# Feed-forward-in by seven half-size products in place of eight, with GpSimd making every low part of the weight blocks

## The chip, the cores and the metric

The kernel runs on one core of a Trainium2 chip. The metric is the device time of one execution in microseconds; before the change the median of three runs is 1623.85 us (1623.75 to 1624.42). TensorE multiplies (PE in the profile, its weight loads PEld), VectorE (DVE) and ScalarE (ACT) work on rows, GpSimd (POOL) here only splits weights and adds squares, and SyncE (SP) issues the DMAs.

## The reference

Two trunk layers over 512 latent and 128 context tokens of width 1024 (640 columns in all, kept transposed: features on partitions, tokens along the free axis). A layer is

```
mods = silu(cond) @ w_ada + b_ada          # shift1, scale1, gate1, shift2, scale2, gate2
h  = rms_norm(x) * (1 + scale1) + shift1
x  = x + gate1 * mixers(h @ w_in) @ w_out  # pooling, neighbourhood attention, gated linear attention
h2 = rms_norm(x) * (1 + scale2) + shift2
hg, hu = split(h2 @ w_ffn_in)              # 1024 -> 2 x 2816
x  = x + gate2 * ((silu(hg) * hu) @ w_ffn_out)
```

Latent and context tokens have their own conditioning, so every modulation exists twice. The change concerns `h2 @ w_ffn_in` alone: 22 pairs of 128 output columns, one of hg and one of hu, in each layer.

## The kernel before

Every matrix product is made in two-part precision. A weight tile (128 x 1024: eight K blocks of 128 rows by 128 output columns) is loaded to `w_raw`; ScalarE copies it to the rounded `w_hi` (`high`, L643), GpSimd subtracts to get `w_lo` (`low`, L572; in the mixers VectorE does, L997). The rows have a high and a low part too (`h_hi`, `h_lo`; `y_hi`, `y_lo`), and the product is hi x hi + hi x lo + lo x hi. One tile is therefore 8 K blocks x 3 products x 2 column halves of 320 = 48 matmuls (L1451; the first tiles L1416). `w_raw`, `w_hi`, `w_lo` and the PSUM accumulators `acc` have two buffers, by the tile's parity.

The feed-forward runs in three chunks of 8, 8 and 6 pairs. In a chunk TensorE makes the pairs (gate tile, up tile), then the eight output tiles, whose K runs over the chunk's hidden rows. Normalisation is applied after the product: VectorE multiplies a gate tile by `rstd` out of PSUM (L1332), ScalarE makes silu, VectorE takes the up tile (L1337) and multiplies (L1342), ScalarE writes the high part `y_hi` (L847), VectorE the low part `y_lo` (L1348). The `shift2` term enters as two extra columns of `h`, whence 322 columns in the second half.

VectorE also computes 56 rows of modulations that are needed late (`late_mods`, L1308): a row of `w_ada` (512 KB, double-buffered in `mod_w`) is multiplied by the two conditioning rows, two products with a sum per row, and a bias is added (L882). In layer 0 each pair has two rows, and every second output tile of the first chunk one; layer 1 has eight more. After an output tile VectorE adds it to `x` (`update`, L1291).

Each engine works through its own list in the order in which the program is written, and waits on counting semaphores: an instruction that waits holds all behind it on its engine. SP's queue is such a list too: a weight tile's load waits until its buffer's low part was made, a row's load until the row two before it was used.

## Time and profile before

| what | value |
|---|---|
| median of three runs | 1623.85 us (1623.75 to 1624.42) |
| profiled execution, first to last instruction | 1622.4 us |
| TensorE busy | 1569.7 us (97%), 12104 matmuls |
| VectorE, ScalarE, GpSimd busy | 1035.9, 596.2, 421.5 us |
| feed-forward of layer 0 and layer 1 | from about 373 to 840 and 1153 to 1622 us |
| granted TensorE clock, mean | 0.992 |

The profiled execution's span is 1.45 us below the median; what lies around the span isn't in the profile, and that is all that the profile says of this execution's own time. Matmuls are pipelined, so one that is listed with 0.31 us follows the last by less; a stretch of the chain divided by its count gives the rate.

### The profile page before, as it was taken

Reading aid. Unit: us, or ns where it says so; the run is one execution under the profiler, and the core shown is the slowest. Engines: PE = TensorE matmul, PEld = TensorE weight load, DVE = VectorE, ACT = ScalarE, POOL = GpSimd, SP = SyncE. Lnnn points to the kernel's source line nnn. Section 1 sums busy time; section 2 is a strip of 40 time slices with the busy share of each in tenths; the row PEclk is TensorE's granted clock in tenths of the full one; section 3 lists DMA queues with packets and bytes.
Section 4 is the critical chain, followed back from the end, with each engine's and each line's share of the span. In section 5 each row is a group of like instructions: output and inputs, shape, how many; then the busy total and the mean of one; then the engine's idle time right before and its main releaser. Section 6 shows DMA issues by size and latency. Waiting matters only on the chain.

```text
span 1622.4 us, 29271 instructions
## 1 busy us (share of the span) xinstructions
PE 1569.7 (97%) x12104; PEld 1507.0 (93%) x12104; DVE 1035.9 (64%) x1875; ACT 596.2 (37%) x1099; POOL 421.5 (26%) x174
## 2 busy tenths in 40 slices
PE   4989999899999999999999999999999999999999
PEld 3878888899999999999988898879999999999998
DVE  4665888688885688338787778786777323331432
ACT  4382655443221122112346665544422112221221
POOL 0000000063433443333350000005443333333332
PEclk9899999999999999999999999999999999999999
DMA  9246322124443345234232122212233222222222
GB/s 352 86 144 227 125 75 73 55 66 156 145 139 117 124 149 155 78 120 146 94 117 66 29 92 92 76 52 65 93 115 117 78 65 78 78 71 73 78 65 104
DMA packets 55867, 171.49 MB, mean 106 GB/s; under 512 B 6496, under 2 KB 15968, under 8 KB 55520
## 3 DMA queue, kind: packets, MB, share of 16 engines
q1 hardware_dynamic: 55776, 170.27, 32.2%
q8 instruction: 58, 0.95, 0.2%
q14 instruction: 33, 0.27, 0.1%
HBM read 166.44 MB, written 3.80 MB: 105 GB/s over the span
## 4 chain that ended last, share of the span: by engine, by line
PE 86%; DVE 7%; ACT 4%; issue 1%; DMA 1%; SPq 0%; DVEq 0%; PEldq 0%; ACTq 0%
PE acc L1451 61%; PE acc L1434 10%; PE acc L1416 5%; PE banks_OX L1635 1%; PE banks_OX L1701 1%; PE bank_S L1603 1%; PE bank_P L1620 1%; PE bank_S L1647 1%; ACT prob L759 1%; PE acc L1620 1%; PE acc L1470 1%; DVE w_lo L997 1%; DVE h_lo L890 0%; ACT kk L707 0%; ACT cond_rows L707 0%
## 5 line engine op out<-in xcount | busy, mean ns | idle before, releaser
L572 POOL TENSOR_TENSOR w_lo<-w_raw,w_hi 128x1024 fp32r<-128x1024 f32 (+1 forms) x149 | 387.3, 2599 | 1184.9 <-ACT w_hi L643 1184.9
L643 ACT ACTIVATE w_hi<-w_raw 128x1024 fp32r<-128x1024 f32 (+2 forms) x193 | 199.3, 1033 | 654.5 <-PE acc L1451 596.0
L1451 PE MATMUL acc<-h_hi,w_hi 128*128 128x320 f32 (+1 forms) x1456 | 335.3, 312 | 0.0
L1451 PE MATMUL acc<-h_lo,w_hi 128*128 128x320 f32 (+1 forms) x1456 | 334.8, 311 | 0.0
L1451 PEld LDWEIGHTS acc<-h_hi,w_hi 128*128 128x128 f32 x1456 | 246.3, 189 | 1.4 <-issue 0.9
L1451 PEld LDWEIGHTS acc<-h_lo,w_hi 128*128 128x128 f32 x1456 | 245.9, 189 | 0.0
L1451 PE MATMUL acc<-h_hi,w_lo 128*128 128x320 f32 (+1 forms) x1456 | 230.3, 310 | 0.0
L1451 PEld LDWEIGHTS acc<-h_hi,w_lo 128*128 128x128 f32 x1456 | 219.7, 189 | 0.0
L1291 DVE SCALAR_TENSOR_TENSOR x<-acc,mods,x 128x320 f32<-128x320 f32 (+2 forms) x192 | 72.6, 434 | 222.2 <-PE acc L1451 200.7
L1451 PE MATMUL acc<-y_hi,w_hi 128*128 128x320 f32 x808 | 183.8, 309 | 0.0
L1451 PE MATMUL acc<-y_lo,w_hi 128*128 128x320 f32 x808 | 183.8, 309 | 0.0
L1434 PE MATMUL acc<-h_hi,w_hi 128*128 128x322 f32 (+1 forms) x512 | 165.2, 323 | 2.1 <-DVE w_lo L997 1.9
L1434 PE MATMUL acc<-h_lo,w_hi 128*128 128x322 f32 (+1 forms) x512 | 161.8, 316 | 0.3 <-PE bank_P L1373 0.3
L1434 PE MATMUL acc<-h_hi,w_lo 128*128 128x322 f32 (+1 forms) x512 | 161.0, 314 | 0.0
L1308 DVE SCALAR_TENSOR_TENSOR mod_w<-mod_w,cond_rows 128x1024 f32<-128x1024 f32 x56 | 136.4, 2435 | 1.9
L1451 PEld LDWEIGHTS acc<-y_hi,w_hi 128*128 128x128 f32 x808 | 135.1, 188 | 0.0
L1451 PEld LDWEIGHTS acc<-y_lo,w_hi 128*128 128x128 f32 x808 | 135.1, 188 | 0.0
L1451 PE MATMUL acc<-y_hi,w_lo 128*128 128x320 f32 x808 | 127.2, 309 | 0.0
L1342 DVE SCALAR_TENSOR_TENSOR tmp<-tmp,shift_cols 128x512 f32<-128x512 f32 x88 | 122.4, 1432 | 1.6
L1451 PEld LDWEIGHTS acc<-y_hi,w_lo 128*128 128x128 f32 x808 | 120.7, 188 | 0.0
L1434 PEld LDWEIGHTS acc<-h_hi,w_hi 128*128 128x128 f32 x512 | 97.5, 190 | 5.4 <-DVE w_lo L997 2.5
L1337 DVE TENSOR_TENSOR tmp<-acc,rstd 128x640 f32<-128x640 f32 x44 | 36.3, 825 | 100.6 <-PE acc L1451 99.8
(261 smaller groups left out, 2192.8 us busy)
## 6 DMA issues: line engine op xcount, KB each, us to landing
w_raw<-in_w SPq DMA_DIRECT2D x174, 512.0 KB, 3.5
mod_w<-in_w_ada SPq DMA_DIRECT2D x56, 512.0 KB, 4.4
w_gm<-in_w_ada SPq DMA_DIRECT2D x24, 512.0 KB, 5.9
bias<-in_bias SPq DMA_DIRECT2D x24, 384.0 KB, 4.2
w_ada<-in_w_ada SPq DMA_DIRECT2D x16, 512.0 KB, 13.1
w_raw<-in_w SPq DMA_DIRECT2D x16, 384.0 KB, 3.1
x<-in_x SPq DMA_DIRECT2D x4, 640.0 KB, 9.3
out_x<-x SPq DMA_DIRECT2D x8, 320.0 KB, 3.9
```

Source lines behind the costliest of these rows:

```text
L572: pool.tensor_tensor(w_lo[p][:, 0:n], raw[p][:, 0:n], w_hi[p][:, 0:n].bitcast(F32), ALU.subtract).then_inc(lo_made[p], 1)
L643: act.activation(w_hi[p][:, 0:n], raw[p][:, 0:n], ACT.Copy).then_inc(hi_made[p], 1)
L759: act.activation(prob[:, e, 0:w], neg_s[:, e, 0:w], ACT.Exp, bias=stat(0, n, e), scale=-1.0, accum_out=stat(1, n, e)).then_inc(prob_made, 1)
L997: dve.tensor_tensor(w_lo[p][:, 0:n], raw[p][:, 0:n], w_hi[p][:, 0:n].bitcast(F32), ALU.subtract).then_inc(lo_made[p], 1)
L1291: ins = dve.scalar_tensor_tensor(out=xs, in0=acc[p][:, half, first:last], scalar=mods[:, l * NMOD + gates + m, s:s + 1], in1=xs, op0=ALU.m ...
L1308: dve.scalar_tensor_tensor(out=to, in0=mod_w[p][:], scalar=1.0, in1=cond_rows[:, s, :], op0=ALU.mult, op1=ALU.mult, accum_out=mods[:, row, ...
L1337: dve.tensor_tensor(two(tmp[:, 1, 0:T]), acc_all(1), two(rstd[:]), ALU.mult)
L1342: ins = dve.scalar_tensor_tensor(out=tmp[:, 1, cols], in0=tmp[:, 1, cols], scalar=shift_cols[:, 1, s:s + 1], in1=tmp[:, 0, cols], op0=ALU. ...
L1416: mm = pe.matmul(acc[slot][:, j % 2, 0:m.shape[-1]], w[:, k * P:(k + 1) * P], m, start=start and n < 2, stop=stop and n >= 6 * kts - 2 and ...
L1434: mm = pe.matmul(acc[slot][:, half, 0:m.shape[-1]], w[p][:, k * P:(k + 1) * P], m, start=at % n == 0, stop=at % n == n - 1)
L1451: mm = pe.matmul(acc[p][:, half, 0:m.shape[-1]], w[:, k * P:(k + 1) * P], m, start=w is w_hi[p] and k == 0 and part is hi, stop=w is w_lo[ ...
L1620: mm = pe.transpose(head_p[e][:, i * P:(i + 1) * P], prob[:, e, i * P:(i + 1) * P], ident)
```

## The change

Four pairs of a layer stay as they were. The 18 others become units. A unit has a 2 x 2 block matrix of weights (A11, A12: gate columns by first and second half of K; A21, A22: up columns) and a 2 x 2 block matrix of rows (b11, b12: first half of K by first and second half of the columns; b21, b22). The four quarter results C11 to C22 come from seven block products instead of eight, in Winograd's form: the weight sums S1 = A21 + A22, S2 = S1 - A11, S3 = A11 - A21, S4 = A12 - S2, and the row combinations t1 = b12 - b11, t2 = b22 - t1, t3 = b22 - b12, t4 = b21 - t2. A block is 4 K blocks x 3 products on 320 columns = 12 matmuls, a unit 84 where a pair had 96. The rows must be complete before they are combined, so once a layer `x` is scaled by gain and `rstd`, shifted (ScalarE), and seven combinations with their high and low parts are made, during the plain pairs and the first unit.

TensorE's order in a unit u is A11(u), S1(u), A22(u-1), S2(u), A12(u), S4(u), S3(u). PSUM is used in place: A11's product is copied out by ScalarE (`copy1`), S2's is accumulated onto it, copied (`copy2`), S3's accumulated onto that; VectorE adds copies to the banks to make C11, C12 and C22 and multiplies silu by up half by half. The seven weight operands are made high by ScalarE and low by GpSimd in half tiles of 512 columns; the two buffers of `w_hi` and `w_lo` serve as four slots, so a block's high waits for the block four before it. The four sums are made by VectorE one unit ahead. The chunks are now 8, 7 and 7 pairs. The modulation rows are moved: in layer 0 one in each of the last two plain pairs and one per unit, two per output tile in chunk 0, two and one by turns in chunk 1; in layer 1 one in each of the first four units and four more in output tiles. Weights of units are loaded in pairs of tiles into `w_raw` and two new buffers `w_unit`.

The core of the diff:

```diff
-FF_CHUNKS = (8, 8, 6)
+FF_CHUNKS = (8, 7, 7)
+PLAIN = 4
...
+def blocks_of(c):
+    out, n = [], CHUNK_UNITS[c]
+    for i in range(n):
+        out += [(i, "A11"), (i, "S1")] + ([(i - 1, "A22")] if i else []) + [(i, k) for k in ("S2", "A12", "S4", "S3")]
+    return out + [(n - 1, "A22")]
+BLOCKS = [blocks_of(c) for c in range(len(FF_CHUNKS))]
+def block_slot(c, b):
+    last = len(BLOCKS[c]) - 1
+    return {last - 2: 2, last - 1: 3, last: 2}.get(b, b % ROUND)
...
+        for c, n in enumerate(CHUNK_UNITS):
+            if c == 0:
+                for j in range(PLAIN):
+                    take((l, "plain", j), int(l == 0 and j >= 2))
+            for i in range(n):
+                take((l, "unit", FIRST_OF[c] + i), int(l == 0 or c == 0))
+            for m in range(KT):
+                take((l, "out", c, m), ((2, 2 - m % 2, 0)[c] if l == 0 else 2 * int(c == 0 and m < 2)))
...
+                    if i >= 2:
+                        sp.wait_ge(plain_low, lows_made(l, c, i - 2, "A22"))
+                        sp.wait_ge(sum_low, lows_made(l, c, i - 2, "S3"))
...
+                    for m in range(KT):
+                        if m + 2 < KT:
+                            load(start + m + 2)
+                        if m + 1 < KT:
+                            load_mods("out", c, m + 1)
...
+                    for b, (i, kind) in enumerate(BLOCKS[c]):
+                        if b == len(BLOCKS[c]) - 1:
+                            low(start)
+                        pool.wait_ge(block_hi, blocks_done(l, c, b))
+                        pool.tensor_tensor(in_slot(w_lo, c, b), weight(unit_pair(c, i), kind), in_slot(w_hi, c, b).bitcast(F32),
+                                           ALU.subtract).then_inc(plain_low if kind[0] == "A" else sum_low, 1)
...
+                def block_high(c, b):
+                    i, kind = BLOCKS[c][b]
+                    pair_ = unit_pair(c, i)
+                    if kind[0] == "A":
+                        act.wait_ge(unit_in[pair_], 32 * pair_loads(l, c, i))
+                    else:
+                        act.wait_ge(unit_sums, sums_made(l, c, i, kind))
+                    earlier = slot_before(c, b)
+                    if earlier is None:
+                        p = block_slot(c, b) // 2
+                        act.wait_ge(tile_done[p], 1 + slot_uses(l, OUT_AT[c] + p))
+                    else:
+                        act.wait_ge(block_done, blocks_done(l, c, earlier))
+                    act.activation(in_slot(w_hi, c, b), weight(pair_, kind), ACT.Copy).then_inc(block_hi, 1)
...
+                def unit_high_rows(c, i):
+                    u = FIRST_OF[c] + i
+                    j = PLAIN + u
+                    act.wait_ge(hid_made, l * NHID + j + 1)
+                    row = y_hi[:, hid_row(j), :]
+                    act.activation(row[:, 0:HALF], bank_a(u), ACT.Copy)
+                    act.activation(row[:, HALF:T], bank_c(u), ACT.Copy).then_inc(hid_hi, 1)
...
+                    highs_after(-1)
+                    if c == 0:
+                        combo_high("b22")
+                        combo_high("t3")
+                    for b, (i, kind) in enumerate(blocks):
+                        u = FIRST_OF[c] + i
+                        n = l * NUNIT + u
+                        act.wait_ge(block_done, blocks_done(l, c, b))
+                        if kind == "A11":
+                            act.wait_ge(c11_made, n)
+                            act.activation(copy1[:], bank_a(u), ACT.Copy).then_inc(copy1_made, 1)
+                        if kind == "S1":
+                            if u >= 2:
+                                act.wait_ge(c22_made, n - 1)
+                            act.activation(copy5[u % 2][:], bank_c(u), ACT.Copy).then_inc(copy5_made, 1)
+                        if kind == "S2":
+                            act.wait_ge(c12_made, n)
+                            act.activation(copy2[:], bank_a(u), ACT.Copy).then_inc(copy2_made, 1)
+                            if i:
+                                unit_high_rows(c, i - 1)
+                        if kind == "S4":
+                            act.wait_ge(c11_made, n + 1)
+                            act.activation(tmp[:, 0, 0:HALF], bank_b(u), ACT.Silu).then_inc(half_silu, 1)
+                        if kind == "S3":
+                            act.wait_ge(c12_made, n + 1)
+                            act.activation(bank_c(u), bank_c(u), ACT.Silu).then_inc(half_silu, 1)
+                        if b == len(blocks) - 4:
+                            out_high(c, 0)
+                        highs_after(b)
+                        if c == 0 and b == 0:
+                            combo_high("t4")
...
-                        for s, to in enumerate((products, mod_w[p][:])):
-                            if s:
-                                dve.wait_ge(mod_used, 2 * r + 1)
+                        for s in range(2):
+                            dve.wait_ge(mod_used, 2 * r + s)
                             dve.scalar_tensor_tensor(
-                                out=to, in0=mod_w[p][:], scalar=1.0, in1=cond_rows[:, s, :], op0=ALU.mult, op1=ALU.mult,
+                                out=products, in0=mod_w[p][:], scalar=1.0, in1=cond_rows[:, s, :], op0=ALU.mult, op1=ALU.mult,
...
+                def weight_sum(c, i, kind):
+                    if i >= CHUNK_UNITS[c]:
+                        return
+                    pair_ = unit_pair(c, i)
+                    dve.wait_ge(unit_in[pair_], 32 * pair_loads(l, c, i))
+                    one, two_, op = {"S1": ("A21", "A22", ALU.add), "S2": ("S1", "A11", ALU.subtract),
+                                     "S4": ("A12", "S2", ALU.subtract), "S3": ("A11", "A21", ALU.subtract)}[kind]
+                    if kind != "S3" and i:
+                        dve.wait_ge(sum_low, lows_made(l, c, i - 1, kind))
+                    if kind != "S1":
+                        dve.wait_ge(unit_sums, sums_made(l, c, i, kind) - 1)
+                    dve.tensor_tensor(weight(pair_, kind), weight(pair_, one), weight(pair_, two_), op).then_inc(unit_sums, 1)
...
+                for c, start in enumerate(OUT_AT):
+                    for i in range(CHUNK_UNITS[c]):
+                        if i:
+                            take_c22(c, i - 1)
+                        if i:
+                            second_half(c, i - 1)
+                        if c == i == 0:
+                            combo_low("b22")
+                            combo_low("t3")
+                        late_mods("unit", FIRST_OF[c] + i)
+                        weight_sum(c, i + 1, "S1")
+                        if i:
+                            first_half(c, i - 1)
+                        weight_sum(c, i + 1, "S2")
+                        if i:
+                            unit_low_rows(c, i - 1)
+                        if c == i == 0:
+                            combo_low("t4")
+                        take_c11(c, i)
+                        take_c12(c, i)
+                        weight_sum(c, i + 1, "S4")
+                        weight_sum(c, i + 1, "S3")
+                    last = CHUNK_UNITS[c] - 1
+                    take_c22(c, last)
+                    second_half(c, last)
+                    first_half(c, last)
+                    unit_low_rows(c, last)
+                    if c == len(OUT_AT) - 1 and l + 1 < DEPTH:
                         dve.memset(squares, D * EPS / P).then_inc(sum_zeroed, 1)
                         gains(l + 1, 0, 0, KT)
                     for m in range(KT):
-                        update(start + 2 * n + m, m, GATE2)
-                        if c < len(FF_CHUNKS) - 1:
-                            late_mods(start + 2 * n + m)
+                        update(start + m, m, GATE2)
+                        late_mods("out", c, m)
...
+                    w_h, w_l = in_slot(w_hi, c, b), in_slot(w_lo, c, b)
+                    c_h, c_l = combo[COMBO_OF[kind]]
+                    for k in range(HALF_K):
+                        for w, part in ((w_h, c_h), (w_h, c_l), (w_l, c_h)):
+                            first_, last_ = k == 0 and w is w_h and part is c_h, k == HALF_K - 1 and w is w_l
+                            mm = pe.matmul(to, w[:, k * P:(k + 1) * P], part[:, k, :], start=opens and first_, stop=last_,
+                                           skip_group_check=not opens)
+                    mm.then_inc(block_done, 1)
```

VectorE, one pair of layer 0 before, with its two modulation rows (`acc0` the gate tile, `acc1` the up tile):

```order
L1332 TENSOR_TENSOR tmp<-acc0,rstd 128x640 [waits hid_made,tile_done0]
L1333 COPY shift_cols<-acc0 128x2
L1308 SCALAR_TENSOR_TENSOR banks_OX,mods<-mod_w0,cond_rows 128x1024 [waits mod_in0,rows_made]
L1308 SCALAR_TENSOR_TENSOR mod_w0,mods<-mod_w0,cond_rows 128x1024 [waits mod_used]
L1308 SCALAR_TENSOR_TENSOR banks_OX,mods<-mod_w1,cond_rows 128x1024 [waits mod_in1]
L1308 SCALAR_TENSOR_TENSOR mod_w1,mods<-mod_w1,cond_rows 128x1024 [waits mod_used]
L882 TENSOR_TENSOR mods<-mods,b_ada 128x2 [waits mod_used]
L882 TENSOR_TENSOR mods<-mods,b_ada 128x2
L1337 TENSOR_TENSOR tmp<-acc1,rstd 128x640 [waits hid_lo,tile_done1,dve_step]
L1338 COPY shift_cols<-acc1 128x2
L1342 SCALAR_TENSOR_TENSOR tmp<-tmp,shift_cols 128x512 [waits silu_made,acc_free1]
L1342 SCALAR_TENSOR_TENSOR tmp<-tmp,shift_cols 128x128
```

VectorE now, one unit of layer 0 (i = 2 of chunk 0; `bank_S`, `bank_P` and `acc1` hold the quarter results, `w_raw` and `w_unit` the two pairs of weight buffers), from its modulation row on; ahead of these rows stand two on PSUM, C22 and the second half product of the unit before:

```order
L1597 SCALAR_TENSOR_TENSOR banks_OX,mods<-mod_w0,cond_rows 128x1024 [waits mod_used,mod_in0,rows_made]
L1597 SCALAR_TENSOR_TENSOR banks_OX,mods<-mod_w0,cond_rows 128x1024 [waits mod_used]
L1172 TENSOR_TENSOR mods<-mods,b_ada 128x2 [waits mod_used]
L1665 TENSOR_TENSOR w_S1<-w_unit1 128x512 [waits sum_low,unit_in0,dve_step]
L1688 TENSOR_TENSOR bank_P<-bank_P,tmp 128x320 [waits block_done]
L1665 TENSOR_TENSOR w_S2<-w_S1,w_unit0 128x512 [waits unit_sums,sum_low,unit_in0]
L1696 TENSOR_TENSOR y_lo<-bank_P,y_hi 128x320 [waits hid_hi]
L1697 TENSOR_TENSOR y_lo<-acc1,y_hi 128x320
L1704 TENSOR_TENSOR acc0<-acc0,copy1 128x320 [waits copy1_made,block_done]
L1711 TENSOR_TENSOR acc1<-acc1,copy2 128x320 [waits copy2_made,block_done]
L1665 TENSOR_TENSOR w_S4<-w_unit0,w_S2 128x512 [waits unit_sums,sum_low,unit_in0]
L1665 TENSOR_TENSOR w_unit1<-w_unit0,w_unit1 128x512 [waits unit_sums,unit_in0]
```

Before, the row products stood between the two tiles of a pair; now the next unit's sum S1 and the first half product (L1688), on which ScalarE waits, stand behind them.

ScalarE, one pair before:

```order
L643 ACTIVATE w_hi0<-w_raw0 128x1024 [waits tile_done0,raw_in0]
L843 ACTIVATE tmp<-tmp,shift_cols 128x512 [waits acc_free0]
L843 ACTIVATE tmp<-tmp,shift_cols 128x128
L643 ACTIVATE w_hi1<-w_raw1 128x1024 [waits tile_done1,raw_in1]
L847 ACTIVATE y_hi<-tmp 128x640 [waits hid_made]
```

ScalarE now, one unit of chunk 1, from the end of its A11 on (L1033 are the highs of blocks, L1116, L1120 and L1123 the three PSUM copies, L1047 and L1048 the high rows of the unit before, L1128 the silu of the first half):

```order
L1116 ACTIVATE copy1<-bank_S 128x320 [waits c11_made,block_done]
L1033 ACTIVATE w_hi1<-w_unit0 128x512 [waits block_done,unit_in0]
L1120 ACTIVATE copy5_0<-acc1 128x320 [waits c22_made,block_done]
L1033 ACTIVATE w_hi0<-w_S4 128x512 [waits block_done,unit_sums]
L1033 ACTIVATE w_hi0<-w_unit1 128x512 [waits block_done,unit_sums]
L1123 ACTIVATE copy2<-bank_S 128x320 [waits c12_made,block_done]
L1047 ACTIVATE y_hi<-bank_P 128x320 [waits hid_made]
L1048 ACTIVATE y_hi<-acc1 128x320
L1033 ACTIVATE w_hi1<-w_raw0 128x512 [waits block_done,unit_in1]
L1033 ACTIVATE w_hi1<-w_S1 128x512 [waits block_done,unit_sums]
L1128 ACTIVATE tmp<-acc0 128x320 [waits c11_made,block_done]
L1033 ACTIVATE w_hi0<-w_unit1 128x512 [waits block_done,unit_in0]
```

The highs of the next unit's first blocks (the two L1033 behind L1048) now stand behind the high rows, which wait for VectorE's first half product by `hid_made`.

SP, output tiles of chunk 0 in layer 0 before (`in_w` is a weight tile, `in_w_ada` a modulation row):

```order
L527 DMA mod_w1<-in_w_ada 128x1024 [waits mod_used]
L465 DMA w_raw1<-in_w 128x1024 [waits lo_made1]
L527 DMA mod_w0<-in_w_ada 128x1024 [waits mod_used]
L465 DMA w_raw0<-in_w 128x1024 [waits lo_made0]
L465 DMA w_raw1<-in_w 128x1024 [waits lo_made1]
L527 DMA mod_w1<-in_w_ada 128x1024 [waits mod_used]
L465 DMA w_raw0<-in_w 128x1024 [waits lo_made0]
```

and now:

```order
L595 DMA w_raw1<-in_w 128x1024 [waits lo_made1]
L657 DMA mod_w0<-in_w_ada 128x1024 [waits mod_used]
L657 DMA mod_w1<-in_w_ada 128x1024 [waits mod_used]
L595 DMA w_raw0<-in_w 128x1024 [waits lo_made0]
L657 DMA mod_w0<-in_w_ada 128x1024 [waits mod_used]
L657 DMA mod_w1<-in_w_ada 128x1024 [waits mod_used]
L595 DMA w_raw1<-in_w 128x1024 [waits lo_made1]
```

Each weight tile's load now has two rows' loads ahead of it, each of which waits until the row two before it was used.

## Rows read from the trace of the kernel before

**Rows 1.** The page: busy time (part 1), chain by engine, line (part 4).

```profile
PE 1569.7 (97%) x12104; PEld 1507.0 (93%) x12104; DVE 1035.9 (64%) x1875; ACT 596.2 (37%) x1099; POOL 421.5 (26%) x174
...
PE 86%; DVE 7%; ACT 4%; issue 1%; DMA 1%; SPq 0%; DVEq 0%; PEldq 0%; ACTq 0%
PE acc L1451 61%; PE acc L1434 10%; PE acc L1416 5%; PE banks_OX L1635 1%; PE banks_OX L1701 1%; PE bank_S L1603 1%; PE bank_P L1620 1%; PE bank_S L1647 1%; ACT prob L759 1%; PE acc L1620 1%; PE acc L1470 1%; DVE w_lo L997 1%; DVE h_lo L890 0%; ACT kk L707 0%; ACT cond_rows L707 0%
```

**Rows 2.** Chain in order of time: start us, us, what.

```profile
229.13 4.75 PE acc L1434 x32
...
376.62 106.79 PE acc L1451 x720
```

**Rows 3.** Feed-forward stretches: length; busy PE, PEld, DVE, ACT, POOL; clock; DMA share, GB/s.

```profile
377.00:485.00 108.00, 108.00 (x730) 108.00 (x729) 93.42 (x132) 29.79 (x40) 41.34 (x16) 1.00 0.46 143
...
1270.00:1433.00 163.00, 163.00 (x1104) 163.00 (x1104) 50.32 (x75) 36.81 (x46) 57.47 (x23) 1.00 0.24 74
```

**Rows 4.** GpSimd in order of time: start us, us, instruction, [idle before].

```profile
406.33 3.08 POOL L572 TENSOR_TENSOR w_lo<-w_raw,w_hi 128x1024 fp32r<-128x1024 f32 x1 [4.72 <-ACT w_hi L643]
413.45 2.39 POOL L572 TENSOR_TENSOR w_lo<-w_raw,w_hi 128x1024 fp32r<-128x1024 f32 x1 [4.04 <-ACT w_hi L643]
...
796.90 1.84 POOL L572 TENSOR_TENSOR w_lo<-w_raw,w_hi 128x768 fp32r<-128x768 f32 x1 [4.38 <-ACT w_hi L643]
```

**Rows 5.** VectorE in order of time, same columns.

```profile
329.25 1.53 DVE L893 TENSOR_TENSOR h_lo<-mods,h_hi 128x2 fp32r<-128x2 f32 x1
...
405.13 0.82 DVE L1332 TENSOR_TENSOR tmp<-acc,rstd 128x640 f32<-128x640 f32 x1 [1.08 <-PE acc L1451]
...
405.94 1.22 DVE L1308 SCALAR_TENSOR_TENSOR banks_OX<-mod_w,cond_rows 128x1024 f32<-128x1024 f32 x1
...
407.25 3.23 DVE L1308 SCALAR_TENSOR_TENSOR mod_w<-mod_w,cond_rows 128x1024 f32<-128x1024 f32 x1
...
413.27 0.82 DVE L1337 TENSOR_TENSOR tmp<-acc,rstd 128x640 f32<-128x640 f32 x1
```

**Rows 6.** VectorE by form: busy us, mean ns of one, idle before.

```profile
L997 DVE TENSOR_TENSOR w_lo<-w_raw,w_hi 128x512 fp32r<-128x512 f32 x4 | 2.7, 687 | 0.0
...
L959 DVE SCALAR_TENSOR_TENSOR tmp<-bank_P,tmp 128x320 f32<-128x320 f32 x4 | 1.9, 481 | 0.0
```

**Rows 7.** ScalarE by form.

```profile
L847 ACT ACTIVATE y_hi<-tmp 128x640 fp32r<-128x640 f32 x44 | 32.5, 739 | 138.5 <-DVE tmp L1342 138.5
...
L643 ACT ACTIVATE w_hi<-w_raw 128x512 fp32r<-128x512 f32 x4 | 2.5, 628 | 6.0 <-PE acc L1451 6.0
...
L653 ACT ACTIVATE root<-bank_P 128x320 f32<-128x320 f32 x4 | 1.8, 438 | 0.4
```

**Rows 8.** TensorE in order of time: the first matmuls of the next tile.

```profile
404.93 0.45 PE L1451 MATMUL acc<-h_hi,w_hi 128*128 128x320 f32 x2
```

**Rows 9.** VectorE in order of time, first out tile of chunk 0.

```profile
490.73 1.13 DVE L1291 SCALAR_TENSOR_TENSOR x<-acc,mods,x 128x320 f32<-128x320 f32 x3 [1.24 <-PE acc L1416]
491.78 1.22 DVE L1308 SCALAR_TENSOR_TENSOR banks_OX<-mod_w,cond_rows 128x1024 f32<-128x1024 f32 x1
...
493.10 3.24 DVE L1308 SCALAR_TENSOR_TENSOR mod_w<-mod_w,cond_rows 128x1024 f32<-128x1024 f32 x1
...
496.38 0.16 DVE L882 TENSOR_TENSOR mods<-mods,b_ada 128x2 f32<-128x2 f32 x1
```

**Rows 10.** The page: DMA issues (part 6), KB each, us to landing.

```profile
w_raw<-in_w SPq DMA_DIRECT2D x174, 512.0 KB, 3.5
mod_w<-in_w_ada SPq DMA_DIRECT2D x56, 512.0 KB, 4.4
```

**Rows 11.** Stretches of layer 0's mixers, columns as in rows 3.

```profile
288.00:292.00 4.00, 2.31 (x18) 1.74 (x20) 3.85 (x17) 0.83 (x4) 0.00 (x0) 0.93 0.00 0
292.00:294.00 2.00, 2.00 (x14) 1.67 (x12) 1.96 (x5) 0.00 (x0) 0.00 (x0) 0.50 0.00 0
305.00:316.00 11.00, 8.80 (x65) 7.54 (x63) 8.59 (x18) 5.99 (x10) 0.00 (x0) 1.00 0.07 15
```

520 lines of the change are left out of this document (393 added, 127 removed).

## The prediction, made before the changed kernel was run

> **What bounds the kernel now.** I read the page's busy shares and chain first: TensorE is busy for 97% of the span and holds 86% of the chain, 61 points of it at line L1451, the loop that both feed-forward products run in [rows 1]. The chain in order of time then shows the feed-forward without a gap: 720 matmuls in 106.79 us, 148.3 ns each [rows 2]. So 96 matmuls of a tile pair take 14.2 us, and a matmul left out there is worth 0.148 us as long as nothing else becomes late. Next, the stretches: from 377 to 485 us VectorE is busy 93 of 108 us and GpSimd 41; in layer 1, where no modulation rows are left, VectorE is busy 50 of 163 [rows 3]. The room beside TensorE is large in layer 1 and small in layer 0.
>
> What the busy times hide is in the timelines of GpSimd and VectorE. A low part of 1024 elements takes GpSimd 2.39 us alone, but 3.08 when it starts at 406.33, while VectorE is inside a product of two SBUF operands (405.94, 1.22 us); that product lets go at about 407.02, 2.39 before GpSimd ends at 409.41. VectorE's next such product starts at 407.25 and takes 3.23 instead of 1.22: it ends 1.07 after GpSimd does [rows 4, 5]. So an operation of VectorE with both operands in SBUF and one of GpSimd exclude each other for the whole of each, and take turns; even one on two columns took 1.53 us. An operation with one operand in PSUM is free of it (413.27: 0.82 us, inside GpSimd's 413.45 low part, itself 2.39) [rows 4, 5].
>
> **What it removes.** 36 units (18 pairs, two layers) of 84 instead of 96 matmuls: 432 x 0.148 = 64 us. The order within a block (two with the high weights, one with the low, into one half) already stands at L1434, where 32 take 4.75 us [rows 2], the same 148 ns, so the new order costs nothing. Floor of a unit: 84 x 0.148 = 12.4 us, a block 1.78.
>
> **What a unit adds.** GpSimd's undisturbed low parts take 2.39 us for 1024 columns and 1.84 for 768 [rows 4], thus 2.15 ns an element and 0.19 fixed: 1.29 us for 512, seven of them 9.0 us. VectorE gets four weight sums on SBUF operands (0.69 each; the product of 1024 columns excludes for 1.07, so I take half, 0.53, for 512 columns) and seven operations on 320 PSUM columns (0.48) [rows 6]. In 22 of the 36 units (18 in layer 0, four in layer 1) one modulation row stands between them: two products of 1.31 us from start to start, 1.07 exclusive, and a two-column add. ScalarE: seven highs of 0.63, seven passes over 320 columns of 0.44 [rows 7], 7.5 us of 12.4.
>
> Units without a row: exclusive time 9.0 + 4 x 0.53 = 11.2, under 12.4, and VectorE's own 4 x 0.6 + 7 x 0.48 = 5.8 leaves room for its waits: 12.4 us, full gain, 14 times.
>
> Units with a row: exclusive time 9.0 + 2.1 + 2.1 + 0.1 = 13.4, already 1.0 above the floor. The order on VectorE makes it worse. Take zero as the moment when TensorE begins unit u (blocks end at 1.8, 3.6, 5.3, 7.1, 8.9, 10.7, 12.4), a consumer starting 0.2 behind TensorE [rows 5, 8]. VectorE's sum S4 ends at 0.0, held up by the low part of S1; then they take turns: low A22 to 1.25, sum S3 to 1.8, low S2 to 3.1 (VectorE meanwhile takes C22 and the second half product, both PSUM), first row product to 4.1, low A12 to 5.4, second row product to 6.5, low S4 to 7.8, the add, low S3 to 9.15, sum S1 of unit u+1 to 9.7, first half product to 10.2. Only on that does ScalarE go on, in order, with the two rows of unit u-1, the high of A11 of u+1 (11.6) and GpSimd with its low part (12.9): TensorE, through at 12.4, waits 0.5. VectorE's sum S4 of u+1 then ends 13.5 after the last one, so it falls behind; carried on by the same rules the next two units take 13.7 and 14.75. I take 14.2, 1.8 above the floor: 22 x 1.8 = +39 us. Bounds: the exclusion alone, +1.0 (22 us); every one of seven two-operand operations waiting a whole low part, 2.4 + 2.8 + 3.4 + 7 x 1.29 = 17.6, +5, which TensorE's own waits for GpSimd make unlikely beyond +3 (66 us); 0 if VectorE's waits all fell into idle time.
>
> The Trainium skill, "Advanced Engine Details and Errata", section Mode Summary, says that GpSimd shares VectorE's second SBUF port and blocks with two-port ("2p") Vector instructions; read by its table those are double-speed single-operand ones, so read narrowly the sums and row products, none of them of that kind, would be free. Rows 5 show the opposite for products of two operands; by that reading all units would cost 12.4, as in rival B.
>
> **First unit of a layer.** Behind the four plain pairs ScalarE must write y_hi (0.74), the highs of S2 and A12 (0.63 each), those of b22 and t3 (1280 columns, an estimate of 1.3 each from the 0.74 for 640), and only then copy1 (0.44), for which TensorE's third block waits: 5.0 us [rows 7]. That chain begins with the plain pair's product, about 2.0 behind its last tile (0.2, then the 0.82 of L1332 and a column copy [rows 5], then about as long for the product on 640 columns), so 7.0 against the 3.55 of two blocks: 3.4 us of waiting. VectorE comes late to that tile by the row sums, lows and weight sums that now stand ahead of it: after tile 6 some 6.7 us of them plus two or three low parts, against 7.1 us of the tile, about 3 us. Bounds 3 and 9, I take 6: 2 x 6 = +12.
>
> **Out stage of layer 0.** Chunk 0 gets two modulation rows per tile instead of one in two. A tile of 48 matmuls lasts 48 x 0.148 = 7.1; the row of before, with one low part in it, takes VectorE from 491.78 to 496.38, 4.6 us [rows 9]. Update 1.05 + 4.6 + a second row 2.6 + add 0.2 = 8.5. Update 7, for which S1 of the next chunk waits, ends at 7.3 + 7 x 8.5 + four sums and their waits for low parts 3.5 + 1.05 = 71.4, while TensorE wants it at 8 x 7.1 + 1.8 = 58.6: +13. The queue of SP adds to it: the load of tile m+3 stands behind the loads of rows of m+1, which wait for VectorE's use of rows two back, and a row lands 4.4 us and a weight tile 3.5 us after issue [rows 10], so part of the wait falls on tiles 4 to 7. Bounds 0 (low parts in gaps) to 20. Chunk 1, 1.5 rows a tile of 6.2 us: even tiles 8.2, odd ones 5.5, update 7 at 60 against 51; with half of the low parts beside the updates, +6 (0 to 9).
>
> **Small terms.** At each of six chunk ends the first out tile's high and low part (2.1 to 2.4 us) start when the last unit's A12 is done and have the 3.55 us of two blocks; +0.3 each, +2 in all. The same weight tiles are loaded as before; the memset of att and the w_lr load, moved, lie beside idle time of VectorE and SP: 0, up to 1 if that idle time is gone. Clock: granted 1.00 in the feed-forward, and 1.00 from 305 to 316 where TensorE is busy 8.8 of 11 us; but after a stretch busy 2.31 of 4 us it was 0.50, the lower of its two levels (1.2 GHz), for 2 us at least [rows 11]. The longer waits here (first units, both out stages, about five places) would each cost 1 to 2 us: +4, 0 to 15.
>
> **Sum.** -64 + 39 + 12 + 13 + 6 + 2 + 4 = +12 on a profiled span of 1622.4; the median of the runs, 1623.85, is 1.45 above that span. 1623.85 + 12 = 1636.
>
> **Rivals.** (A) The exclusion holds but VectorE's order costs no more: units with a row at 13.4 (+22), first units +6, out stages +8, rest +3: -64 + 39 = -25, 1599. For it: my turn-taking is strict, and GpSimd may run ahead by up to four blocks; against: rows 9 show a plain row already 2.0 late with far less GpSimd work. It decides in layer 0's units: below 14.2 us each they win, above they lose. This is the side opposite to my forecast. (B) No exclusion that matters, TensorE bound throughout: -64 + 3 to 12, about 1570. For it: VectorE's busy sum in a row unit is 5.8 + 2.6 = 8.4 of 12.4; against: rows 5. (C) Slower still: each wait in row units also drops the clock. The Trainium skill, "TensorE: Matmul & The Clock Gate", section HAM oscillation, tells of kernels whose engine falls to half rate in every gap between bursts. Rows 11 show both a drop and, at 80% busy, none. If a third of the 18 later row units lost 1.5 us so and the out stages were at their upper ends (+10): 1636 + 9 + 15 = 1660. (D) That the blocks run at another rate than 148 ns since each third matmul changes weights: against it stands L1434; nothing for it, no price worth keeping.
>
> **Chances.** Forecast (1622 to 1650) 0.45, A 0.25, B 0.12, C 0.18. The forecast's own range crosses no change, which a measurement of this kernel tells only beyond 0.2%, 3.2 us: slower 0.55, same 0.08, faster 0.37. To hold eight in ten the range leaves out most of B and the tail of C: 1582 to 1668.
>
> **What would show it.** Units of layer 1, chunks 1 and 2, at 12.4 us, and those of layer 0 at 13.5 to 14.8; VectorE's row products at 2.3 to 2.6 us instead of 1.22 in units; waits of TensorE's third block on copy1 at the first unit; S1 of the first unit of chunk 1 waiting for VectorE's update (L1291 before). Wrong if layer 0's units also run at 12.4 (B), or if TensorE's waits in units end on ScalarE's highs without VectorE being late.

## The result and the profile after

The changed kernel takes 1627.99 us in the median (1626.49 to 1631.71, seven runs) against 1623.1 (1622.11 to 1624.42, seven runs): ratio 1.0036, interval 1.0025 to 1.0047, so 0.36% slower. Forecast were 1636, 0.74% slower, in a range of 1582 to 1668. The direction was right and the time lies in the range, but the loss is 4.9 us and not 12, and the terms behind it were off in both directions. The profiled execution spans 1626.2 us, 3.8 more than before. That small sum hides two large ones: from its first matmul to its last, the feed-forward of layer 0, where most modulation rows are, takes 497.2 us instead of 470.9, and that of layer 1 takes 450.1 instead of 470.1.

The page of the changed kernel, busy time by engine and the chain by engine:

```profile
PE 1522.2 (94%) x11672; PEld 1447.6 (89%) x11672; DVE 1196.0 (74%) x2084; ACT 730.4 (45%) x1473; POOL 624.1 (38%) x354
...
PE 59%; DVE 24%; issue 5%; ACT 4%; DMA 4%; POOL 3%; SPq 0%; DVEq 0%; ACTq 0%; PEldq 0%
```

TensorE has 432 matmuls and 47.5 us of work less than in [rows 1], and VectorE's share of the chain has gone from 7% to 24%: what left TensorE came back as waiting for VectorE. What TensorE waits for, by line (us in total, times, longest), the waits that the kernel before did not have:

```profile
PE acc L2263 <- POOL w_lo L761: 8.9, 12, 3.3
PE acc L2263 <- DVE x L1581: 8.8, 1, 8.8
PE acc L1884 <- ACT w_hi L824: 8.1, 5, 2.8
PE bank_S L2263 <- ACT copy L1116: 5.7, 2, 3.5
PE acc L2263 <- DVE shift_cols L1739: 5.5, 2, 3.0
...
PE bank_P L2263 <- POOL w_lo L761: 5.0, 5, 1.1
...
PE bank_S L2263 <- POOL w_lo L761: 4.3, 5, 1.0
...
PE acc L1884 <- DVE x L1581: 3.8, 1, 3.8
```

L2263 is the unit block, L1884 the out tiles. The engines named last are GpSimd and ScalarE in most rows, but the stretches show who is full (length; busy PE, PEld, DVE, ACT, POOL; clock; DMA): the first and the second unit of layer 0, its first out stage, the first and second unit behind it, four units with a row, the second out stage, and at the end seven units of layer 1 without rows. (An out stage is taken from the end of the last unit's block, which TensorE makes within its first tile.)

```profile
426.87:445.92 19.05, 13.84 (x74) 13.38 (x73) 18.57 (x19) 8.53 (x13) 10.91 (x6) 0.82 0.08 28
445.92:463.90 17.98, 14.28 (x87) 13.72 (x85) 17.22 (x25) 7.68 (x17) 12.61 (x8) 0.91 0.24 89
...
495.01:556.80 61.79, 56.79 (x374) 56.09 (x373) 55.97 (x84) 9.11 (x11) 23.44 (x9) 0.97 0.45 156
556.80:578.04 21.24, 12.45 (x74) 12.22 (x73) 19.79 (x34) 4.03 (x8) 9.18 (x6) 0.76 0.50 174
578.04:593.50 15.46, 13.01 (x86) 12.24 (x84) 14.78 (x21) 7.62 (x17) 11.39 (x8) 1.00 0.27 102
593.50:647.10 53.60, 51.04 (x337) 49.35 (x337) 50.95 (x65) 26.49 (x57) 47.58 (x29) 1.00 0.32 119
663.90:721.10 57.20, 50.62 (x327) 50.10 (x326) 52.13 (x80) 8.48 (x11) 21.78 (x9) 0.94 0.42 149
...
1350.90:1437.10 86.20, 86.20 (x590) 86.14 (x589) 49.90 (x73) 46.05 (x95) 64.93 (x48) 1.00 0.21 73
```

Seven units of layer 1 take 86.2 us, 12.31 each, with no wait at all. Units with a row take 53.6 / 4 = 13.4, and VectorE is busy for 95% of them. The first two units of a layer take 37.0 us where TensorE's own part is 10.55 + 12.31 = 22.9 (10.55 is the first unit of a chunk in layer 1: six blocks); VectorE is busy 97% there. Busy includes the time in which an instruction stands and waits for GpSimd, as VectorE's list within a unit shows (start, us):

```profile
595.63 0.47 DVE L1675 TENSOR_TENSOR tmp<-copy,bank_P 128x320 f32<-128x320 f32 x1
...
596.62 1.33 DVE L1597 SCALAR_TENSOR_TENSOR banks_OX<-mod_w,cond_rows 128x1024 f32<-128x1024 f32 x1
...
598.05 2.14 DVE L1597 SCALAR_TENSOR_TENSOR banks_OX<-mod_w,cond_rows 128x1024 f32<-128x1024 f32 x1
...
600.28 1.06 DVE L1172 TENSOR_TENSOR mods<-mods,b_ada 128x2 f32<-128x2 f32 x1
```

and GpSimd's at the same time:

```profile
595.12 1.75 POOL L761 TENSOR_TENSOR w_lo<-w_raw,w_hi 128x512 fp32r<-128x512 f32 x1
596.83 2.27 POOL L761 TENSOR_TENSOR w_lo<-w_S,w_hi 128x512 fp32r<-128x512 f32 x1
599.06 2.27 POOL L761 TENSOR_TENSOR w_lo<-w_unit,w_hi 128x512 fp32r<-128x512 f32 x1
```

The turns of [rows 4, 5] are here in every unit with a row: a low part of 1.28 us becomes 2.27 beside a product, the next product 2.14, and the addition on two columns 1.06. The first product takes only 1.33: it starts 0.25 us before the low part that is running ends.

The sum of the prediction against the profile, stage by stage:

| term | forecast | measured |
|---|---|---|
| 36 units in place of pairs | -64 | 36 x (14.24 - 12.31) = -69.5 |
| units with a row, 16 of the 22 | +28 of the +39 | +23 |
| first two units of each layer, the row in each included | +12 and 7 of the 39 | 14.2 + 11.9 = +26 |
| out stages of layer 0, with the first unit behind each and its row | +19 and 4 of the 39 | 17.9 + 9.9 = +28 |
| chunk ends and the rest of the feed-forward | +2 | +1 |
| clock | +4 | about 13, inside the rows above |
| outside the feed-forward | 0 | -3 |

The forecast put 1.8 us on each of 22 rows; six of these stand in units that the next two lines measure as a whole, so their 11 us are counted there. Of the measured +23, 17 is the pace of 16 units (13.39 instead of 12.31) and 5 more the second unit behind each out stage (15.5 and 16.4 us). With 1.8 us of waits that the kernel before had at its chunk ends and this one has not, the sum is +3.7, against 3.8 in the spans. The -3 is in layer 1's mixers, where one stretch of 20 us had a granted clock of 0.83 before and 1.00 after with the same work.

### The profile page after: what moved, and what is told of

Same layout as the page of the kernel before. It is cut to its first block, busy times and chain, and to the rows that moved or that the text cites. A ratio compares the mean times of both kernels' runs of the same rounds, so it can differ in the third digit from the quotient of the medians.

```text
span 1626.2 us, 29732 instructions
## 1 busy us (share of the span) xinstructions
PE 1522.2 (94%) x11672; PEld 1447.6 (89%) x11672; DVE 1196.0 (74%) x2084; ACT 730.4 (45%) x1473; POOL 624.1 (38%) x354
## 4 chain that ended last, share of the span: by engine, by line
PE 59%; DVE 24%; issue 5%; ACT 4%; DMA 4%; POOL 3%; SPq 0%; DVEq 0%; ACTq 0%; PEldq 0%
PE acc L1884 21%; PE acc L1867 10%; DVE banks_OX L1597 9%; PE acc L1849 5%; PE acc L2263 5%; PE bank_P L2263 4%; DVE w_S L1665 3%; PE bank_S L2263 3%; POOL w_lo L761 3%; PE banks_OX L2068 1%; PE banks_OX L2134 1%; PE bank_S L2036 1%; DVE mods L1172 1%; DMA w_raw<-in_wu 1%; DVE x L1581 1%
## 5 line engine op out<-in xcount | busy, mean ns | idle before, releaser
L745 POOL TENSOR_TENSOR w_lo<-w_raw,w_hi 128x1024 fp32r<-128x1024 f32 (+1 forms) x77 | 197.7, 2568 | 842.2 <-ACT w_hi L824 842.2
L1884 PE MATMUL acc<-y_hi,w_hi 128*128 128x320 f32 x808 | 187.2, 313 | 11.9 <-ACT w_hi L824 8.1
L761 POOL TENSOR_TENSOR w_lo<-w_S,w_hi 128x512 fp32r<-128x512 f32 x108 | 173.7, 1608 | 60.9 <-ACT w_hi L1033 60.9
L1884 PE MATMUL acc<-y_lo,w_hi 128*128 128x320 f32 x808 | 186.5, 312 | 0.0
L1597 DVE SCALAR_TENSOR_TENSOR banks_OX<-mod_w,cond_rows 128x1024 f32<-128x1024 f32 x112 | 181.4, 1620 | 4.3 <-DMA mod_w<-in_w_ada 0.9
L1884 PEld LDWEIGHTS acc<-y_hi,w_hi 128*128 128x128 f32 x808 | 137.2, 191 | 13.4 <-issue 5.7
L761 POOL TENSOR_TENSOR w_lo<-w_unit,w_hi 128x512 fp32r<-128x512 f32 x80 | 125.2, 1566 | 51.0 <-ACT w_hi L1033 51.0
L1884 PEld LDWEIGHTS acc<-y_lo,w_hi 128*128 128x128 f32 x808 | 137.3, 191 | 0.0
L1884 PE MATMUL acc<-y_hi,w_lo 128*128 128x320 f32 x808 | 127.3, 309 | 0.0
L1884 PEld LDWEIGHTS acc<-y_hi,w_lo 128*128 128x128 f32 x808 | 120.7, 188 | 0.0
L761 POOL TENSOR_TENSOR w_lo<-w_raw,w_hi 128x512 fp32r<-128x512 f32 x64 | 99.9, 1562 | 31.0 <-ACT w_hi L1033 31.0
L1867 PEld LDWEIGHTS acc<-h_hi,w_hi 128*128 128x128 f32 x512 | 96.8, 189 | 5.5 <-DVE w_lo L1286 2.4
L1867 PEld LDWEIGHTS acc<-h_lo,w_hi 128*128 128x128 f32 x512 | 96.6, 189 | 2.1 <-issue 1.0
L1867 PEld LDWEIGHTS acc<-h_hi,w_lo 128*128 128x128 f32 x512 | 96.5, 188 | 1.1 <-issue 0.4
L1033 ACT ACTIVATE w_hi<-w_S 128x512 fp32r<-128x512 f32 x108 | 67.5, 625 | 65.9 <-DVE w_S L1665 29.9
L2263 PE MATMUL acc<-b_hi,w_hi 128*128 128x320 f32 x288 | 90.3, 314 | 1.6 <-POOL w_lo L761 1.6
L2263 PE MATMUL acc<-b_lo,w_hi 128*128 128x320 f32 x288 | 89.4, 310 | 0.0
## 6 DMA issues: line engine op xcount, KB each, us to landing
w_ada<-in_w_ada SPq DMA_DIRECT2D x16, 512.0 KB, 13.7
```

Source lines behind the costliest of these rows:

```text
L745: pool.tensor_tensor(w_lo[p][:, 0:n], raw[p][:, 0:n], w_hi[p][:, 0:n].bitcast(F32), ALU.subtract).then_inc(lo_made[p], 1)
L761: pool.tensor_tensor(in_slot(w_lo, c, b), weight(unit_pair(c, i), kind), in_slot(w_hi, c, b).bitcast(F32), ALU.subtract).then_inc(plain_lo ...
L1033: act.activation(in_slot(w_hi, c, b), weight(pair_, kind), ACT.Copy).then_inc(block_hi, 1)
L1597: dve.scalar_tensor_tensor(out=products, in0=mod_w[p][:], scalar=1.0, in1=cond_rows[:, s, :], op0=ALU.mult, op1=ALU.mult, accum_out=mods[: ...
L1867: mm = pe.matmul(acc[slot][:, half, 0:m.shape[-1]], w[p][:, k * P:(k + 1) * P], m, start=at % n == 0, stop=at % n == n - 1)
L1884: mm = pe.matmul(acc[p][:, half, 0:m.shape[-1]], w[:, k * P:(k + 1) * P], m, start=w is w_hi[p] and k == 0 and part is hi, stop=w is w_lo[ ...
```

## The experiments

In all of them the ratio is to the kernel before; the changed kernel's is 1.0036. "Two units" are two neighbouring units with a row in the middle of chunk 1 of layer 0 (26.8 us in the changed kernel).

**Which rows cost what.** Two runs leave the row products out (they are made on two columns), once in units (shown) and once in out stages (`"out"` in place of `"unit"`):

```diff
-  out=products, in0=mod_w[p][:], scalar=1.0, in1=cond_rows[:, s, :], ...
+  n_cols = 2 if key[0] == "unit" else D
+  out=products[:, 0:n_cols], in0=mod_w[p][:, 0:n_cols], in1=cond_rows[:, s, 0:n_cols], ...
```

> The products of the modulation rows in units are made on 2 columns instead of 1024 (the modulations come out wrong); loads, waits and the rows of out stages stay. All theories agree that row units then run as those without a row, 12.3 us instead of 13.4 (two units 24.6 instead of 26.78), and the second unit of each chunk loses most of its excess (3 to 5 us each). Gain 22 x 1.08 = 24 us at least, up to 40 with the second units: 1588 to 1604. If the pace stays near 13.4, the loads of the unit's weights set it and not the rows.

> The products of the modulation rows in out stages are made on 2 columns instead of 1024 (the modulations come out wrong); everything else stays. Theory: VectorE is late in the out stages of layer 0 by its rows alone, so the excess of those stages goes (63.6 to 56.6 us in chunk 0, 59.0 to 49.3 in chunk 1), and with it the wait of 8.8 us of S1 of the next chunk's first unit and the 2 us at the lower clock behind it: 27 us, about 1600. Rival: the out stages wait for high parts that wait for loads queued behind row loads; then, with the loads of rows still made, 10 us or more of the excess stays: above 1610.

Without rows in units 1603.34 us (0.9884, 0.9867 to 0.9900): two units take 24.6, the second units of chunks 12.3 to 14.6, and the gain is at the low end of what was expected. Without rows in out stages 1597.89 (0.9849, 0.9832 to 0.9865): the first out stage takes 54.57 us instead of 61.79, with TensorE never idle, and the first units behind both take 10.6.

```profile
493.02:547.59 54.57, 54.57 (x374) 54.57 (x373) 29.48 (x98) 9.23 (x11) 19.78 (x9) 1.00 0.55 201
```

So the row products cost the changed kernel 24.6 us in units and 30.1 in out stages; their loads, which both runs still make, are not what costs it. Without rows in units the first unit of layer 0 did not get shorter (19.4 us), and that of layer 1 lost 1.5 (17.1).

**Exclusion, VectorE's time, or the loads.** Two runs tell apart what in the rows sets the pace of units. In the first, the row products of units take their second operand from PSUM, at full length; in the second, the weight loads are cut to an eighth:

```diff
-  in1=cond_rows[:, s, :]
+  in1=products if key[0] == "unit" else cond_rows[:, s, :]
```

```diff
-  sp.dma_start(unit_raw[pair_][tile][:], a["wu"][..., tile]
+  w_ = KT * P if i < 2 else P
+  sp.dma_start(unit_raw[pair_][tile][:, 0:w_], a["wu"][..., tile, :, 0:w_]
```

> The products of the modulation rows in units keep their 1024 columns, but take their second operand from PSUM (the bank pair that they write to) instead of the conditioning row in SBUF, so the modulations come out wrong. Theory 1, the exclusion with GpSimd: a product lasts 1.2 to 1.4 us throughout, GpSimd's low parts in units lose 2.1 us of waits, and row units run at 12.3 to 12.6 us, near the kernel with short rows (1588 to 1606). Theory 2, VectorE's own time and order: VectorE still spends 2.6 us or more on a row, and row units stay at 13.2 to 13.4: 1622 to 1628.

> From the third unit of a chunk on, each load of a unit's weight tile moves 128 of its 1024 columns, so the rest is that of two units before (the outputs come out wrong). Theory 3, the chain through the two weight buffers: a load can only start when GpSimd's low part of S3 two units back is done, lands 4.4 us later, and the next sum waits for it; loads that land 2 us earlier take 1 us off each second row unit: two units 25.8 or less, 1612 to 1618. Theory 1, the exclusion: two row units stay at 26.6 to 26.8, and the time within 3 us of the changed kernel.

With the PSUM operand 1607.65 (0.9900, 0.9883 to 0.9916); two units of it, the form of its row products there, and two units of the run with short loads:

```profile
587.60:612.20 24.60, 24.60 (x170) 24.60 (x169) 18.56 (x33) 13.42 (x28) 19.68 (x15) 1.00 0.36 130
```

```profile
L1597 DVE SCALAR_TENSOR_TENSOR banks_OX<-mod_w,banks_OX 128x1024 f32<-128x1024 f32 x4 | 4.9, 1224 | 0.1
```

```profile
592.92:619.71 26.79, 25.53 (x169) 24.67 (x169) 25.92 (x33) 13.25 (x29) 23.78 (x15) 1.00 0.16 50
```

VectorE still spends 2.45 us on a row, and the cost of the row is gone: a product is 1.22 us whatever GpSimd does. Short loads change nothing (1630.32; 1.0047, 1.0030 to 1.0064), although VectorE was seen to wait 0.36 to 0.63 us for such a load in every second unit. So what a row costs in units is the exclusion, and neither VectorE's own 2.45 us nor the loads. By the Trainium skill, "Advanced Engine Details and Errata", section Mode Summary, read narrowly, only double-speed single-operand instructions would block; the run with the PSUM operand shows that the products with both operands in SBUF do block (1.33 and 2.14 us in a unit against 1.22, and 13.4 us a unit against 12.3), so rival B falls here.

**What the exclusive time limits.** If only the exclusive time counted, making two of the seven low parts on VectorE (about 0.53 of it in place of 1.28) would free the units. A second run adds work to VectorE that is not exclusive:

```diff
+  DVE_LOWS = ("S1", "S2")
...
+  if kind in DVE_LOWS:
+      continue
   pool.wait_ge(block_hi, blocks_done(l, c, b))
...
+  dve.wait_ge(block_hi, blocks_done(l, c, b))
+  dve.tensor_tensor(in_slot(w_lo, c, b), weight(unit_pair(c, i), kind), in_slot(w_hi, c, b).bitcast(F32),
+                    ALU.subtract).then_inc(dve_low, 1)
```

```diff
+  for spare in (tmp[:, 0, HALF:T], tmp[:, 1, 0:HALF], root[:, 0:HALF])[0:3 if i else 0]:
+      dve.tensor_copy(spare, products[:, 0:HALF])
```

> Of a unit's seven low parts VectorE makes two, those of S1 and S2, and GpSimd five; the rest is the changed kernel. Theory 1, the exclusion: a low part costs 1.28 us of exclusive time on GpSimd and about 0.53 on VectorE, so a row unit has 13.4 - 2 x 0.75 = 11.9 us of it, under the 12.3 of TensorE: row units at 12.3 to 12.6, the out stages unchanged, near the kernel with short rows in units, 1600 to 1608. Theory 2, VectorE's own time and order: VectorE gets 1.4 us more in each unit, row units stay at 13.4 or grow to 14.5: 1628 to 1650.

> Three copies of 320 columns from PSUM, of about 0.45 us each, are added to VectorE's list in every unit but the first of a chunk; they take no part in the exclusion with GpSimd. Theory 2, VectorE's whole time (its own work and its waits for GpSimd) sets the pace of row units: two units go from 26.8 to 29 to 29.5 us, 15 steady row units and some second ones by 1.2 each, 1646 to 1660. Theory 1, the exclusive time alone sets it (13.4 us in a unit): VectorE's added work fits beside GpSimd's, two units stay under 27.4, 1628 to 1636.

The split is slower, 1635.77 (1.0065, 1.0041 to 1.0089), the added copies too, 1639.46 (1.0097, 1.0076 to 1.0117). Two units of each:

```profile
599.91:626.61 26.70, 25.20 (x169) 24.67 (x169) 25.80 (x37) 13.23 (x29) 17.80 (x10) 1.00 0.31 119
```

```profile
609.04:637.02 27.98, 25.67 (x169) 24.67 (x169) 26.87 (x39) 13.24 (x29) 23.27 (x15) 1.00 0.31 114
```

With the split GpSimd is busy for 17.8 us instead of 23.8, and the pace is the same, with VectorE busy for 97% of it. The exclusive sum alone (11.9) would have allowed 12.3: the expectation by it failed. (The whole kernel is slower than the changed one because S1 of the first unit behind an out stage now waits for its low part at the end of VectorE's list, 13.6 us the longest.) The copies, 0.48 us each and 1.2 us a unit from start to start, lengthen a unit by 0.6, and even the units of layer 1 without rows by 0.18. That lies between the two theories, in two units (27.98) and in the whole time. So the exclusive sum does not set the pace by itself, and that the changed kernel's 13.4 equals it is partly chance; VectorE's whole list, its own work plus its waits for GpSimd's turns, fits the split, and the copies by half; why they cost half of their length and not all stays open.

**Half of the exclusion, with nothing left out.** One conditioning row is copied to PSUM once a layer:

```diff
+  dve.tensor_copy(products, cond_rows[:, 0, :])
...
-  in1=cond_rows[:, s, :]
+  in1=products if key[0] != "plain" and s == 0 else cond_rows[:, s, :]
+  if key[0] == "out" and r == first and s == 1:
+      update(OUT_AT[key[1]] + key[2], key[2], GATE2)
```

> Before the first unit of a layer VectorE copies one of the two conditioning rows to the free PSUM banks, so one of the two products of each modulation row in units and out stages has an operand in PSUM; the products go to an unused SBUF tile. In out stages the update stands between the first row's two products. Theory 1: exclusive time of a row unit falls by 1.07 to 12.3 us, so row units run at 12.3 to 12.6; a tile of out stage 0 has 2.39 + 2 x 1.07 = 4.5 us of exclusive time and VectorE 6.5 of 7.1, so the out stages of layer 0 lose most of their excess of 16.8 us and the 10.7 us behind the first: -24 - 20 to -27, 1577 to 1586. If VectorE's order and not the exclusion makes the out stages late, they keep 10 us or more: 1590 to 1600.

1601.87 us (0.9872, 0.9856 to 0.9889), 26 under the changed kernel and 21 under the one before, which is less than expected: two units come to 26.09 in chunk 1 and to 24.6 in chunk 2 with the same list (why not 24.6 in both stays open), and the first out stage to 57.09, but S1 of the next chunk's first unit still waits 6.3 and 5.1 us for the update. VectorE's list there keeps a tile's two additions on two columns, which take 2.34 us where a low part runs and 0.23 where none does. In out stages this run changes the operand and the update's place in the list at once, so their gain can't be split between the two. Two units of chunk 1:

```profile
593.77:619.86 26.09, 25.78 (x168) 24.72 (x168) 22.34 (x33) 13.24 (x29) 21.38 (x15) 1.00 0.35 122
```

**The first units.** Order alone (ScalarE, and VectorE, whose sums S2, S4 and S3 now stand behind the take of tile 7, and whose first unit's row stands behind the next unit's S1 and S2), then this, the split and the PSUM row in one kernel:

```diff
   highs_after(-1)
-  if c == 0:
-      combo_high("b22")
-      combo_high("t3")
...
   if c == 0 and b == 0:
+      combo_high("b22")
+      combo_high("t3")
       combo_high("t4")
...
-  for kind in SUM_ORDER:
-      weight_sum(0, 0, kind)
+  weight_sum(0, 0, "S1")
```

> Order only, at the first unit of a layer: ScalarE makes the high parts of b22 and t3 after copy1, not before; VectorE takes tile 7 out of PSUM before the sums S2, S4 and S3, and makes the row of the first unit after the sums of the second. My account of the first units (TensorE waits for VectorE's late take of tile 7, for copy1 behind two 1.26 us high parts, and for the low part of S1 of the second unit behind the row) then loses its waits of 3.0, 2.2 and 3.3 us and the lower clock behind them: the first two units of a layer take 19.0 + 18.0 and 18.6 + 16.2 us before and 11.5 to 14 each after, 15 to 20 us less in all: 1608 to 1613. Rival: the row combinations themselves (low parts of 2.5 us each beside GpSimd) are what is late, and the waits only move to S4 and S3: under 6 us, above 1622.

> The three edits together: two of the seven low parts on VectorE, one conditioning row in PSUM, and the new order at the first unit. If each removes its own part, -24 (row units), -25 (out stages and the units behind them), -15 to -20 (first units) from 1628: 1558 to 1568, with row units at 12.3. If all three wait for the same thing, the sum falls short by 10 us or more.

The order is worth nothing: 1628.22 (1.0028, 1.0011 to 1.0045). The waits for copy1 and tile 7 fell from 2.2 and 3.0 to 0 and 1.3 us, but waits of 2.4 for the low part of S2 and 4.1 for that of A22 of the first unit took their place, and the two units take 38.0 us in place of 37.0. The three edits together, 1598.67 (0.9844, 0.9827 to 0.9860), fall short by 30 us or more. Their row units do reach what was expected, 12.4 us:

```profile
595.02:619.79 24.77, 24.77 (x170) 24.66 (x169) 23.87 (x37) 13.25 (x29) 15.88 (x10) 1.00 0.35 128
```

So beside the PSUM row the split is worth something in chunk 1 (26.09 without it), though alone it was worth nothing. What stays late is the start of each group: the first two units of the layers still take 35.0 and 33.1 us, with a wait of 7.8 us before S2, and S1 behind the first out stage waits 9.9, each time for a low part that the split gave to VectorE.

Whether the lower clock behind the waits costs anything by itself, with products that nothing uses in the waits:

```diff
+  n_fill = {(0, "S1"): 20, (0, "S2"): 14, (1, "S1"): 20}.get((u, kind), 58 if (l, c, i, kind) == (0, 1, 0, "S1") else 0)
...
+  for k in range(n_fill):
+      pe.matmul(side, combo["b11"][0][:, 0, 0:P], combo["b11"][0][:, 1, :], start=True, stop=True)
```

> Only added products: where TensorE of the changed kernel waits longest in units it first makes products that nothing uses, 20 before S1 of the first unit of a layer, 14 before its S2, 20 before S1 of the second unit, and 58 before S1 of the first unit of layer 0's second chunk (0.147 us each: 2.9, 2.1, 2.9 and 8.5 us, about the waits there). If the lower granted clock behind these waits costs what the spacing of the products says (4.5 + 2.0 us in the first two units of the layers, 2.5 us in chunk 1 of layer 0), it falls by 5 to 9 us: 1619 to 1623. If the clock is no separate cost, since what comes behind the waits waits for VectorE anyway, it stays within 3 us of 1628 or grows by what the products overshoot.

No gain: 1631.26 (1.0052, 1.0038 to 1.0066). In the changed kernel TensorE's products behind a wait of 2.98 us come 0.27 us apart, not 0.147, at a granted clock of 0.52, so mostly at the lower of its two levels (1.2 GHz):

```profile
431.77 0.61 PE L2263 MATMUL acc<-t_hi,w_hi 128*128 128x320 f32 x1 [2.98 <-DVE shift_cols L1739]
432.17 0.47 PE L2263 MATMUL acc<-t_lo,w_hi 128*128 128x320 f32 x1
432.44 0.47 PE L2263 MATMUL acc<-t_hi,w_lo 128*128 128x320 f32 x1
```

With the filling the spacing stays 0.147 in both units, and they take 18.31 + 18.75 us in place of 19.05 + 17.98: what TensorE wins it waits for at the next blocks. The filled places are those to which the spacing gives 9 of some 13 us; the out stages were not filled. The rule of the Trainium skill, "TensorE: Matmul & The Clock Gate", section HAM oscillation, that gaps between bursts bring half rate, agrees with these rows; here the half rate hides under VectorE's lateness.

What is late there was taken away piece by piece. First the combinations b22, t3 and t4 are made on 32 columns; then the rows of the fourth pair and the first unit on 2 as well; then the new order on top of both:

```diff
+  if name in ("b22", "t3", "t4"):
+      ins = act.activation(dst[:, 0:1, 0:32], src[:, 0:1, 0:32], ACT.Copy)
+      continue
...
+  n_cols = 2 if key in (("plain", 3), ("unit", 0)) else D
```

> The three row combinations b22, t3 and t4, whose high and low parts the changed kernel makes while the first unit of a layer runs, are made on 32 of 1280 columns, and TensorE's products take b11, t2 and t1 in their place (the outputs come out wrong); all else stays. Theory: VectorE's and ScalarE's backlog behind the plain pairs makes the first two units late, and these combinations (2.6, 2.5 and 1.5 us on VectorE, 1.26 us each on ScalarE) are most of it: the first unit falls from 19.0 and 18.6 us to 12 to 15, the second from 18.0 and 16.2 to 13.5 to 15, together 12 to 20 us over the two layers, 1608 to 1616. Rival: the late take of tile 7 and the unit's own row and sums are most of it: under 6 us, above 1622.

> As the run with b22, t3 and t4 made on 32 columns, and also the modulation rows of the fourth plain pair (layer 0) and of the first unit of each layer on 2 columns. Theory: VectorE's backlog is a sum of all that stands in its list between tile 6 and the second unit, so another 6 to 7 us of it gone in layer 0 and 3.5 in layer 1 takes the first unit of layer 0 from 18.8 to 14 to 16 us and the second units from 14.1 and 14.8 to 12.3 to 13.4: 5 to 9 us under the run with short combinations alone (1611 to 1616). Rival: what is left of the first unit's excess stands ahead of those rows (tile 7 is taken 3 us late, the lower clock behind that wait); then the first unit of layer 0 stays over 17.5 and only the second units gain: 1 to 4 us.

> As the run before, and with VectorE's take of tile 7 ahead of the sums S2, S4 and S3, and ScalarE's high parts of b22 and t3 behind copy1. Theory: with the backlog gone and tile 7 taken in time, the first units come to 10.6 to 13 us and the second to 12.3 to 13.4: another 4 to 8 us in layer 0 and 3 to 5 in layer 1, 1600 to 1608. Rival: order is worth nothing here either, as in the earlier run of that order: within 3 us of the run before.

1620.49 (0.9991, 0.9979 to 1.0003), 1616.04 (0.9959, 0.9947 to 0.9971) and 1613.99 (0.9938, 0.9919 to 0.9957). The first and second unit of layer 0 in the first two of them:

```profile
425.52:444.33 18.81, 14.81 (x75) 14.17 (x73) 18.12 (x24) 6.04 (x14) 9.71 (x6) 0.73 0.08 29
444.33:458.46 14.13, 12.72 (x86) 12.22 (x85) 13.58 (x21) 7.05 (x16) 11.33 (x8) 1.00 0.31 112
```

```profile
428.41:444.24 15.83, 11.06 (x74) 10.57 (x73) 14.63 (x26) 6.22 (x15) 8.59 (x7) 1.00 0.12 34
444.24:457.52 13.28, 12.48 (x86) 12.22 (x84) 12.73 (x18) 6.99 (x16) 10.51 (x8) 1.00 0.34 120
```

The two units take 37.0, 32.9, 29.1 and 28.3 us in layer 0 and 34.8, 30.6, 28.6 and 28.5 in layer 1, against 22.9 of TensorE: of 14.2 and 11.9 us too many, the combinations are 4.1 and 4.2, the rows 3.8 and 2.0, the order 0.8 and 0.1. The combinations are worth 7.5 us in the whole time, between the theory and its rival, the rows 4.5, a little under the theory, and the order 2.0, as its rival had it. The first run shortens ScalarE's high parts together with VectorE's low parts, so it does not say which of the two was late; that it was VectorE is read from its 97% against ScalarE's 44% of these two units. About 5.5 stay in each layer; of these 1.1 is the second unit's own row, and for the rest (waits of 3 us for tile 7 or, in the new order, for low parts) I have no run that settles it.

**A version that beats both.** The PSUM row, the new order without a row in the first unit, and one bias addition for four out tiles:

```diff
+  if key[0] == "out" and l == 0:
+      if key[2] not in (3, 7):
+          return
...
-  take((l, "unit", FIRST_OF[c] + i), int(l == 0 or c == 0))
+  take((l, "unit", FIRST_OF[c] + i), int(l == 0 or c == 0) if c or i else 0)
```

> The kernel with one conditioning row in PSUM (1601.9), and with it: the order at the first unit as tried, but no modulation row in the first unit of a layer (layer 0 gets one more in its second plain pair, layer 1 one more in an out tile), and in out stages of layer 0 one bias addition for four tiles instead of two in each tile. If VectorE's backlog is what makes the first units late, the first two units of a layer lose 3 to 8 us each pair of 32 to 36; if the two-column additions, which wait for a whole low part, make the out stages late, the waits of S1 of the next chunk for the update (6.3 and 5.1 us) fall under 2: together 1580 to 1592. If neither, 1600.

1596.99 us (0.9834, 0.9819 to 0.9849): 1.7% faster than the kernel before. Its gain over the PSUM row alone is 5 us, less than expected. The row that it moves to the second plain pair waits 3.3 us, for which the profile names no releaser (its load was issued 4.4 us before it starts), and the first unit of layer 0 takes 23.4 us. S1 behind the first out stage still waits 6.1 us for the update, and that stage with the unit behind it is only 2.2 us shorter than with the PSUM row alone, so the additions on two columns were a small part of its lateness.

## Why the prediction was right or wrong

- *The mechanism* (VectorE's operations on two SBUF operands and GpSimd's take turns, and VectorE makes TensorE late wherever a row stands) was right: the runs with short rows, and above all the one with the operand in PSUM, show it. So was the direction, but partly by luck: with the measured pace of 13.4 and all other terms as forecast the sum would have been -3 us, and what kept the kernel slower are first units and out stages larger than forecast.
- *Units with a row at 14.2 us*: this step failed. The exclusion bound of the text, 13.4, is what was measured (13.25 and 13.53 by turns); "carried on by the same rules the next two units take 13.7 and 14.75" was wrong. By its turns both products of a row wait for a whole low part, and its sign was products of 2.3 to 2.6 us; in the trace the first takes 1.33 and only the second waits (2.14). The slip does not add up from unit to unit: VectorE is without work for only 5% of the stretch and GpSimd for 11%, so hardly a turn is lost. For the 22 units the pace is worth 22 x 1.08 = +24 and not +39.
- *The removal*, -64: the blocks run at 0.1466 us a matmul, not 0.148, and the units without a row at 12.31, so it is -69.5.
- *First unit of a layer*, +12, and 7 for the rows in the first two units: mis-sized the other way, measured 26. I summed ScalarE's chain and 3 us of lateness for one unit; the runs show a backlog of VectorE that lasts through two units, and that the order is worth under 1 us in each layer.
- *Out stages*, +13 and +6: measured 17.9 and 9.9, the whole of it due to the rows. Behind the first of them update 7 is what S1 of the next chunk waits for (8.8 us), as forecast; in the second the wait for an update (3.8) falls on an out tile. VectorE's 8.5 us a tile were 8.7, as its updates in the first stage show (start, us):

```profile
509.18 1.14 DVE L1581 SCALAR_TENSOR_TENSOR x<-acc,mods,x 128x320 f32<-128x320 f32 x3
...
517.89 1.14 DVE L1581 SCALAR_TENSOR_TENSOR x<-acc,mods,x 128x320 f32<-128x320 f32 x3
...
526.62 1.13 DVE L1581 SCALAR_TENSOR_TENSOR x<-acc,mods,x 128x320 f32<-128x320 f32 x3
```

  What the sum for the first stage lacked is 1.4 us from there in eight tiles, 1.8 of the last unit's block that stands ahead of the first update, and the lower clock behind the wait (some 2).
- *Clock*, +4: by their spacing, the products at the lower clock cost some 13 us, but filling the waits behind which 9 of them fall gave nothing back. There a term of its own is not borne out: it hides under VectorE's lateness. For the out stages that was not tried.
- *Rivals*: A had the pace of the units right and the first units and out stages wrong, so its sum (1599) was not reached. B is excluded. C's drops in row units did not come (a granted clock of 1.00 in the four shown); they came in the first units and the out stages. C's sum also adds 15 us where its text gives 10 for the out stages, so by its own figures it was 1655 and not 1660.

Errors of -5.5 (removal), -5 (row units), +7 (first units), +5 (out stages), -1, -4 and -3 mostly cancelled in the sum; that the time came within 8 us of the forecast is luck, and the time alone would have told nothing of this.

## What to carry to other kernels

Price an engine by its own work plus its waits for a shared resource, in the order of its list, and compare that with the period: an engine seen busy for 95% of a stage is the first to suspect even where the waits of TensorE name another, and no more than that: "busy" includes standing in a wait for the shared resource, and with all three edits VectorE was busy for 96% of units in which TensorE never waited. Two-operand SBUF work on VectorE beside GpSimd costs both their time; an operand that can sit in a free PSUM bank takes it out of the exclusion, and moving work from GpSimd to VectorE helped only after that (12.4 us a unit instead of 13.05 beside the PSUM row, 13.4 as before without it). Work for which the removed products were the cover (here the modulation rows) has to be placed anew before such a saving counts.

## What the runs showed of the hardware

- An operand in PSUM makes a 1024-column product of VectorE immune to GpSimd: 1.22 us each time, against 1.33 and 2.14 in a unit with both operands in SBUF.
- An addition on two columns cost nearly as much as a low part of GpSimd (1.06 us beside one of 512 columns, 0.16 alone), because it has to wait for its turn.
- Products that only keep TensorE busy held its clock up in the first two units of a layer and gave no time back, since what they waited for was late all the same.
